# A decoder layer with a mixture of experts: expert weights in 2 MB transfers with a new row order, sample rows on four column groups

### What is the reference?

```python
h = rms_norm(x, norm1_g) * (1.0 + sc1) + sh1
proj = h @ w_in                                   # q, k, v, and the columns of the recurrent group
...                                               # attention and recurrent group
x = x + gt1 * (jnp.concatenate([attn, rw], axis=-1) @ w_out)
h2 = rms_norm(x, norm2_g) * (1.0 + sc2) + sh2
logits = h2 @ router_w + router_b                 # top 4 of 32 experts
def expert_block(args):
    e, toks = args
    gu = x_pad[toks] @ w_gu[e] + b_gu[e]
    gate = jnp.minimum(gu[:, :D_EXPERT], SWIGLU_LIMIT)
    up = jnp.clip(gu[:, D_EXPERT:], -SWIGLU_LIMIT, SWIGLU_LIMIT)
    act = (up + 1.0) * gate * jax.nn.sigmoid(gate * SWIGLU_ALPHA)
    return act @ w_down[e] + b_down[e]
```

### What was edited?

The expert weights are loaded two chunks at a time, in DMAs of 2 MB. Row p*8+k of a weight matrix now lies on partition p, so that each partition receives one contiguous piece of 16 KB (before: 8 KB, or two of 4 KB). The columns of the activations are put in the matching order by VectorE: it reads its inputs with a stride of 8 columns and writes them densely, once for the normalised rows and once per expert for the product. The router's weights take the same order. In the two projections the sample tile's 8 rows are computed in four column groups of TensorE: four matmuls of 128 columns, each to its own 32 output partitions, instead of one of 512. ScalarE then copies the four pieces back to one row range.

```diff
@@ projection, ScalarE and TensorE
-                nc.scalar.copy(qk_of(n, t)[0:r, :], m.bank[4 + u % 4][0:r, :]).then_inc(proj_copied, 1)
+                if t < NT:
+                    last = nc.scalar.copy(qk_of(n, t)[0:r, :], m.bank[4 + u % 4][0:r, :])
+                else:
+                    for j in range(4):
+                        last = nc.scalar.copy(qk_of(n, t)[0:r, j * P:(j + 1) * P], m.bank[4 + u % 4][32 * j:32 * j + r, 0:P])
+                last.then_inc(proj_copied, 1)
...
+                    for j in range(4):
+                        last = nc.tensor.matmul(m.bank[4 + u % 4][32 * j:32 * j + r, 0:P], m.ht[:, k, cols_of(t)],
+                                                w[:, k, j * P:(j + 1) * P], start=(k == 0), stop=(k == KT - 1))
@@ output projection and routing
+def in_k_order(kt):
+    return (lambda v: v.rearrange("r (p k) -> r k p", k=kt)), (lambda v: v.rearrange("r (k p) -> r k p", k=kt))
...
-            for i in range(CHUNKS):
-                load_chunk(sp, io, m, 0, i)
+            for j in range(CHUNKS // 2):
+                load_pair(sp, io, m, 0, j)
...
-            act.dma_start(rw, io["router_w"][0].rearrange("(k p) e -> p k e", p=P)).then_inc(q["consts_in"], 16)
+            act.dma_start(rw, io["router_w"][0].rearrange("(p k) e -> p k e", p=P)).then_inc(q["consts_in"], 16)
...
+                if t == NT - 1:
+                    for n in range(2):
+                        act.wait_ge(q["out_mm"], 2 * NT + n + 1)
+                        for j in range(4):
+                            last = nc.scalar.copy(m.x2[0:NB, NT, n * 512 + j * P:n * 512 + (j + 1) * P],
+                                                  m.bank[(2 * NT + n) % 4][32 * j:32 * j + NB, 0:P])
+                        last.then_inc(q["sample_out"], 1)
...
-                link(V.scalar_tensor_tensor(h2[0:r, t % 2, :], m.x2[0:r, t, :], rstd[0:r, t:t + 1], rows[0:r, 2, :],
-                                            ALU.mult, ALU.mult))
-                V.tensor_add(h2[0:r, t % 2, :], h2[0:r, t % 2, :], rows[0:r, 1, :]).then_inc(q["h2_done"], 1)
+                out = by_product(h2[0:r, t % 2, :])
+                link(V.scalar_tensor_tensor(out, by_partition(m.x2[0:r, t, :]), rstd[0:r, t:t + 1],
+                                            by_partition(rows[0:r, 2, :]), ALU.mult, ALU.mult))
+                V.tensor_add(out, out, by_partition(rows[0:r, 1, :])).then_inc(q["h2_done"], 1)
...
+                        for j in range(4):
+                            last = T.matmul(m.bank[i % 4][32 * j:32 * j + r, 0:P], m.ct[:, k, cols_of(t)],
+                                            m.w_out[n][:, k, j * P:(j + 1) * P], start=(k == 0), stop=(k == KT - 1))
@@ experts
+def load_pair(sp, io, m, e, j):
+    gu = j < GU // 2
+    rows, n = (2, 2 * D) if gu else (4, D)
+    k = rows * (j if gu else j - GU // 2)
+    src = io["moe_w_gu" if gu else "moe_w_down"][0].rearrange("e (p k) n -> e p (k n)", p=P)
+    dst = m.wring[:, 2 * j * CH:(2 * j + 2) * CH]
+    sp.dma_start(dst, src[bass.ds(e, 1), :, k * n:(k + rows) * n].rearrange("e p n -> (e p) n")).then_inc(m.pair_in[j], 16)
...
-                for i in range(GU):
-                    sp.wait_ge(q["gu_lo"], GU * b + i + 1)
-                    load_chunk(sp, io, m, e, i)
+                for j in range(GU // 2):
+                    sp.wait_ge(q["gu_lo"], GU * b + 2 * j + 2)
+                    load_pair(sp, io, m, e, j)
...
-                V.tensor_mul(up, up, sig).then_inc(q["act_done"], 1)
+                V.tensor_mul(by_product(gate), by_partition(up), by_partition(sig)).then_inc(q["act_done"], 1)
...
-                transposes(up).then_inc(q["actt_psum"], 1)
+                transposes(gate).then_inc(q["actt_psum"], 1)
```

More of the change, by code:

```diff
@@ L392, in _ @@
                 for k in range(KT):
-                    last = nc.tensor.matmul(m.bank[4 + u % 4][0:r, :], m.ht[:, k, cols_of(t)], w[:, k, :],
-                                            start=(k == 0), stop=(k == KT - 1))
+                    if t < NT:
+                        last = nc.tensor.matmul(m.bank[4 + u % 4][0:r, :], m.ht[:, k, cols_of(t)], w[:, k, :],
+                                                start=(k == 0), stop=(k == KT - 1))
+                        continue
+                    for j in range(4):
+                        last = nc.tensor.matmul(m.bank[4 + u % 4][32 * j:32 * j + r, 0:P], m.ht[:, k, cols_of(t)],
+                                                w[:, k, j * P:(j + 1) * P], start=(k == 0), stop=(k == KT - 1))
                 last.then_inc(proj_mm, 1)
@@ L1501, in mix_and_route @@
         blk_hot = a.take((NT + 1) * TOPK, 2 * BLOCKS)
-        names = ("rows_in consts_in bias_in out_mm x2_done squared ms_done root_done h2_done h2_out "
+        names = ("rows_in consts_in bias_in out_mm sample_out x2_done squared ms_done root_done h2_done h2_out "
                  "h2t_psum h2t_copied logit_mm logit_read top_done exp_done chosen_done rank_mm rank_read count_mm slots_done "
@@ L1506, in mix_and_route @@
         x_in = [sem(f"x_in{i}") for i in range(2)]
+        by_partition, by_product = in_k_order(KT)
         e_of, ob_of, blk_no, lane_no, tok_of = (route[:, 0:EXPERTS], route[:, 0:MORE], route[:, 0:BLOCKS], route[:, 0:P],
@@ L1616, in x2_tile @@
                     c = slice(n * 512, (n + 1) * 512)
-                    dve.wait_ge(q["out_mm"], 2 * t + n + 1)
-                    link(V.tensor_mul(m.x2[0:r, t, c], m.bank[(2 * t + n) % 4][0:r, :], (m.gate_row if t < NT else row_s[:, 0, :])[0:r, c]))
+                    if t < NT:
+                        dve.wait_ge(q["out_mm"], 2 * t + n + 1)
+                    else:
+                        dve.wait_ge(q["sample_out"], n + 1)
+                    link(V.tensor_mul(m.x2[0:r, t, c], m.bank[(2 * t + n) % 4][0:r, :] if t < NT else m.x2[0:r, t, c], (m.gate_row if t < NT else row_s[:, 0, :])[0:r, c]))
                     dve.wait_ge(x_in[t % 2], 16 * (t // 2 + 1))
@@ L1728, in out_tile @@
                     for k in range(KT):
-                        last = T.matmul(m.bank[i % 4][0:r, :], m.ct[:, k, cols_of(t)], m.w_out[n][:, k, :],
-                                        start=(k == 0), stop=(k == KT - 1))
+                        if t < NT:
+                            last = T.matmul(m.bank[i % 4][0:r, :], m.ct[:, k, cols_of(t)], m.w_out[n][:, k, :],
+                                            start=(k == 0), stop=(k == KT - 1))
+                            continue
+                        for j in range(4):
+                            last = T.matmul(m.bank[i % 4][32 * j:32 * j + r, 0:P], m.ct[:, k, cols_of(t)],
+                                            m.w_out[n][:, k, j * P:(j + 1) * P], start=(k == 0), stop=(k == KT - 1))
                     last.then_inc(q["out_mm"], 1)
@@ L1882, in load_dn @@
                     return
-                for i in range(DN):
-                    sp.wait_ge(q["dn_lo"], DN * b + i + 1)
-                    load_chunk(sp, io, m, e, GU + i)
+                for j in range(DN // 2):
+                    sp.wait_ge(q["dn_lo"], DN * b + 2 * j + 2)
+                    load_pair(sp, io, m, e, GU // 2 + j)
             def first(b, further):
@@ L1948, in gu_split @@
                 for i in chunks:
-                    act.wait_ge(m.chunk_in[i], 16 * (b + 1))
+                    act.wait_ge(m.pair_in[i // 2], 16 * (b + 1))
                     if i >= RING:
@@ L1958, in dn_split @@
                 for i in range(DN):
-                    act.wait_ge(m.chunk_in[GU + i], 16 * (b + 1))
+                    act.wait_ge(m.pair_in[(GU + i) // 2], 16 * (b + 1))
                     act.wait_ge(q["gu_used"], GU * (before + 2) - RING + i + 1)
@@ L2246, in program @@
         m.wout_in = [nc.alloc_semaphore(f"wout_in{i}") for i in range(3)]
-        m.chunk_in = [nc.alloc_semaphore(f"chunk_in{i}") for i in range(CHUNKS)]
+        m.pair_in = [nc.alloc_semaphore(f"pair_in{j}") for j in range(CHUNKS // 2)]
         m.x_in = [nc.alloc_semaphore(f"x_in{t}") for t in range(NT + 1)]
```

### What did one profiled run look like?

One profiled execution on the slowest core, in us unless ns is written; L12 is line 12 of the kernel. 1 busy time (PEld: TensorE's weight loads), 2 busy tenths in 40 slices (PEclk: granted clock), 3 DMA queues, 4 the chain that ended last, 5 costly groups with the idle time before them and its releaser, 6 DMA issues. The chain is left out here.

```text
span 1989.6 us, 27968 instructions
## 1 busy us (share of the span) xinstructions
PE 1763.9 (89%) x10263; PEld 1298.5 (65%) x10263; DVE 1472.0 (74%) x1331; ACT 1036.5 (52%) x923; POOL 309.1 (16%) x218
## 2 busy tenths in 40 slices
PE   4399999976697883999999999999999999999992
PEld 0044577643595442788888888788887888888871
DVE  0165344446765444899999999999999999999983
ACT  1011222243231231777777777777777777777760
POOL 0000000001400201022112121221222212222110
PEclk8699999966798995999999999999999999999996
DMA  9841311120002317899999999999999999999954
GB/s 380 333 151 40 102 49 48 70 88 27 22 5 100 100 65 289 308 373 383 379 379 372 388 386 380 383 379 381 383 378 390 380 378 381 379 387 381 376 194 159
DMA packets 113511, 523.64 MB, mean 263 GB/s; under 512 B 14120, under 2 KB 16466, under 8 KB 79368
## 3 DMA queue, kind: packets, MB, share of 16 engines
q1 hardware_dynamic: 100784, 484.72, 62.0%
q0 software_dynamic: 9360, 34.08, 6.9%
q10 hardware_dynamic: 3304, 3.95, 0.6%
HBM read 492.03 MB, written 30.65 MB: 263 GB/s over the span
## 5 line engine op out<-in xcount | busy, mean ns | idle before, releaser
L2016 DVE TENSOR_TENSOR ex_weights_lo<-weight_ring,ex_weights_hi 128x2048 fp32r<-128x2048 f32 x256 | 574.2, 2285 | 4.5 <-ACT ex_weights_hi L1954 1.2
L1954 ACT CAST ex_weights_hi<-weight_ring 128x2048 fp32r<-128x2048 f32 x256 | 487.3, 1913 | 120.2 <-PE banks L2125 91.3
L2104 PE MATMUL banks<-ex_weights_hi,ex_rows_hi_lo 128*128 128x512 f32 x2048 | 516.7, 395 | 3.3 <-ACT ex_weights_hi L1954 3.3
L2104 PEld LDWEIGHTS banks<-ex_weights_hi,ex_rows_hi_lo 128*128 128x128 f32 x2048 | 381.6, 189 | 88.0 <-issue 6.8
L2021 DVE TENSOR_TENSOR ex_weights_lo<-weight_ring,ex_weights_hi 128x2048 fp32r<-128x2048 f32 x128 | 293.2, 2295 | 52.6 <-ACT ex_weights_hi L1961 52.6
L1961 ACT CAST ex_weights_hi<-weight_ring 128x2048 fp32r<-128x2048 f32 x128 | 244.7, 1914 | 101.2 <-PE banks L2104 101.2
L2104 PE MATMUL banks<-ex_weights_lo,ex_rows_hi_lo 128*128 128x512 f32 x1024 | 276.4, 392 | 0.0
L2125 PE MATMUL banks<-ex_weights_hi,ex_rows_hi_lo 128*128 128x512 f32 x1024 | 258.5, 395 | 2.1 <-ACT ex_weights_hi L1961 2.1
L2125 PEld LDWEIGHTS banks<-ex_weights_hi,ex_rows_hi_lo 128*128 128x128 f32 x1024 | 190.6, 189 | 54.2 <-issue 13.2
L2104 PEld LDWEIGHTS banks<-ex_weights_lo,ex_rows_hi_lo 128*128 128x128 f32 x1024 | 193.4, 189 | 41.6
L2125 PE MATMUL banks<-ex_weights_lo,ex_rows_hi_lo 128*128 128x512 f32 x512 | 137.0, 389 | 0.0
(11 more groups left out here) (351 smaller groups left out, 1788.9 us busy)
## 6 DMA issues: line engine op xcount, KB each, us to landing
weight_ring<-in_moe_w_gu SPq DMA_DIRECT2D x256, 1024.0 KB, 10.9
weight_ring<-in_moe_w_down SPq DMA_DIRECT2D x128, 1024.0 KB, 10.8
weight_ring<-in_w_ada SPq DMA_DIRECT2D x8, 3072.0 KB, 30.6
weight_ring<-in_w_in SPq DMA_DIRECT2D x6, 2048.0 KB, 20.8
weight_ring<-in_cache_k SPq DMA_DIRECT2D x24, 256.0 KB, 3.1
weight_ring<-in_cache_v SPq DMA_DIRECT2D x24, 256.0 KB, 3.4
arena<-in_x_prompt SPq DMA_DIRECT2D x8, 512.0 KB, 37.0
weight_ring<-in_w_out SPq DMA_DIRECT2D x2, 2048.0 KB, 12.5
```

Source lines behind the costliest of these rows:

```text
L1954: nc.scalar.copy(hi_of(i), raw_chunk(m, i)).then_inc(q["gu_hi"], 1)
L2016: V.tensor_sub(lo_of(i), raw_chunk(m, i), plain(hi_of(i))).then_inc(q["gu_lo"], 1)
L2104: last = T.matmul(m.bank[n], x[:, i, :], w[:, n * 512:(n + 1) * 512], start=False, stop=(i == GU - 1 and w is lo))
```

### What were the times without the change?

| | before |
|---|---|
| median of 3 runs | 1990.19 us |
| profiled execution, its own time | 1991.43 us |
| its span in the trace | 1989.6 us |
| TensorE matmul busy | 1763.9 us (89%) |
| VectorE busy | 1472.0 us (74%) |
| ScalarE busy | 1036.5 us (52%) |
| moved by DMA | 523.64 MB, mean 263 GB/s |
| gate and up weights | 256 DMAs of 1024 KB, 10.9 us to landing |
| down weights | 128 DMAs of 1024 KB, 10.8 us to landing |

### What was expected?

The prediction took TensorE to set the pace in the expert stage, with the sample tile on the path. Output projection 8.5 us plus input projection 15 us gave 23.5 us, so 1966.7 us; it predicted 1967 us, between 1957 and 1977.

### Did it help?

The edit saved 0.75% of the run time.

The changed kernel takes 1974.19 us (median of 4 runs, 1970.64 to 1977.85) against 1991.17 us for the kernel before in the same comparison: a ratio of 0.9925, 95% interval 0.9902 to 0.9947. By the medians that is 17 us less. The profiled executions differ by 13.6 us in span (1989.6 and 1976.0); the one of the changed kernel was the longest of its four runs.

A forecast was written before the change was run, and what follows sets the result against it.

The forecast's parts named there:

- TensorE sets the pace of the experts: Expert stage: TensorE busy for all 400 us from 1000 to 1400 us, so 2 MB transfers change the stage by nothing.
- Eight rows cost as much as 128: Output projection: the sample tile's eight rows hold TensorE for 15.60 us, as long as a full tile of 128 rows.
- column groups run side by side: Both projections: 128-column pieces overlap; output projection's sample tile 15.60 to 5 us, three input units 7.8 to 2.7 us each.
- The output projection's gain is capped by VectorE: Routing stage, tile 3's transposes: they can start at most 9.4 us earlier, when VectorE has their input ready.
- the forecast 8.5 us: Output projection: gain from its column groups, the 9.4 us cap less about 1 us for extra ScalarE copies.
- the 1 us that the forecast set aside for ScalarE's extra copies: Output projection: copying the sample tile's column pieces back was to take about 1 us off the gain.
- The cap: Routing stage, tile 3: 738.42 - 729.02 = 9.4 us, from VectorE's times in the kernel before.
- the forecast sum of 23.5 us: Whole kernel: 8.5 us from the output projection plus 15 us from the input projection, nothing from the experts.
- The rival: Expert stage: strided product costs VectorE 3 us more per expert, 1.1 us over its room; 35 us back, 2002 us; slower 0.05.

### Why was the prediction right, and where a step missed?

The main cause of the measured 17 us is the sample tile's matmuls in four column groups. With these alone, and the weights as before, the kernel took 1971.3 us against 1992.84 us (ratio 0.9893, interval 0.9877 to 0.991). The 2 MB transfers with the new column order, alone, took 1994.45 us (ratio 1.0013, interval 0.9997 to 1.0028): they bring nothing.

- **TensorE sets the pace of the experts, so larger transfers take nothing off.** This held. TensorE was busy for 400 of 400 us before and after, no wait between 900 and 1900 us named a weight DMA, and the stage took 1159.7 us before and 1160.1 us after. The Trainium skill, "DMA: Bandwidth & Descriptors", section "Measured (HBM→SBUF, 128 partitions, SWDGE, issued from GpSimd)", shows a higher rate at 16 MB than at 1 MB (for DMAs issued another way than here); in this case the rate was 381 GB/s with 1 MB and 382 with 2 MB, since TensorE's use of the weights set it.
- **Eight rows cost as much as 128, and column groups run side by side.** This held. Before, a unit of the input projection took 7.03 us with 8 rows as with 128. A sample unit went from 7.03 to 1.93 us, a factor of 3.6 (forecast: 7.8 to 2.7). Three of them give 15.3 us, where 15 were forecast, and column groups in that projection alone brought the kernel to 1976.65 us, 16 us less (interval 11 to 22). The Trainium skill, "TensorEngine Tiling (Array Packing)", section "Theoretical Speedup", states up to four times for a dimension of 32 or less; the trace agrees with its 3.6.
- **The output projection's gain is capped by VectorE.** The mechanism held: after the change TensorE waits 2.44 us for VectorE's last operation on tile 3 before it can transpose. With the column groups in this projection alone the kernel took 1982.03 us, a ratio of 0.9956 (interval 0.9938 to 0.9974, or 5 to 12 us), in line with the forecast 8.5 us. In its trace the stretch from the sample tile's first matmul in this projection to the experts' first rows is 9.3 us shorter than before (59.2 against 68.5 us), so the 1 us that the forecast set aside for ScalarE's extra copies was not paid.
- **The cap was taken from the old operations: this step missed.** The size of this gain was the term that came out too large: in the whole change that stretch got only 3.9 us shorter (64.6 against 68.5 us). The forecast priced a strided operation at up to twice its time, but only for the product in the expert stage, where there was room for it. The same order is also written in the routing stage, right on the path the forecast had just found: the two operations that end the wait of tile 3, and the two of tile 4. In the changed kernel they took 4.15 instead of 2.55 us and 4.06 instead of 2.52 us, 3.1 us together. The whole change came out 2.9 us above the column groups alone (1974.19 and 1971.3 us). With that term the forecast sum of 23.5 us would have been 20.4, and 1970 us from 1990.19.
- **The clock behind the new wait had no term.** After TensorE's wait of 2.44 us the router's matmuls of tile 3 took 3.26 instead of 1.97 us, at a granted clock of 0.55 instead of 1.00 (between its levels of 1.2 and 2.4 GHz, so mostly the lower): 1.3 us more. With the column groups alone, in both projections, the wait was 2.50 us and these matmuls took 3.62 us; with those of the output projection alone it was 0.83 us and they took 1.97. So the shorter sample tile opened this wait, and where the wait was long, part of the gain was given back. No run changed the wait by itself.
- **The rival, a strided product that takes more than VectorE's spare time in the experts.** The rival needed 3 us more per expert; it cost 2.31 - 1.23 = 1.1 us, against 1.9 us to spare. VectorE's busy time rose by 8.9 us in 400, and TensorE waited for the product once, for 0.56 us in the first expert.

With the 1.3 us of the router's matmuls as well, and without the 1 us for the copies, the sum stays at 1970 us. The rest, up to the measured 1974.19 us, isn't tied to one step. Some of it can be the clock between the attention and the output projection: that stretch took 264.8 us after against 261.4 before, but 265.0 us also in the kernel with only the 2 MB transfers, and 259.0 us with only the input projection changed. So it came and went without regard to the change. A rest of 4 us is also smaller than the spread of the changed kernel's own four runs (7.2 us).

### What carries over to other kernels?

A matmul with few rows holds TensorE as long as one with 128 (7.03 us for 8 rows and for 128 here); look for such leftovers in stages that TensorE paces, and put their columns side by side in column groups. When a change gives an operation a new access pattern, price it at every place where it occurs, first of all where the path will run after the change. A busy DMA engine alone is no sign of a bound: here the DMAs were busy for 0.99 of the time, no wait named them, and transfers of twice the size changed nothing.

### What did the runs show of the hardware?

- Reading fp32 with a stride of 8 elements (32 bytes) slowed VectorE by a factor of 1.6 to 1.9: from 1.23 to 2.00 us where one input was strided, and from 1.23 to 2.31 us for the product with two (128x1024 elements, dense output). The Trainium skill, "SBUF — State Buffer", section "Door 1: The DMA port swizzle (why `[64,N]` ≈ `[32,N]`)", states that SBUF works in lines of 16 bytes and that each access that crosses to a new line pays; the trace agrees in that the times above rose with 32 bytes between neighbours.
- GpSimd's copy of one column of indices (128x1) took 4.85 us on average in the changed kernel and 4.59 us with only the new order, against 0.83 us before and with only the column groups. The page's rows of the kernel before and of the changed one:

```profile
L1926 POOL COPY small<-sum_idx 128x1 int32 (+1 forms) x32 | 26.6, 830 | 440.2 <-ACT ex_plain L1980 440.2
```

```profile
L1957 POOL COPY small<-sum_idx 128x1 int32 (+1 forms) x32 | 155.3, 4854 | 434.7 <-ACT ex_plain L2011 434.7
```

  It goes with the new order. In the changed kernel one such copy starts at 1137.72 us, just after VectorE began three subtractions of weights in a row (1137.29 to 1143.95), and ends at 1144.00. In the kernel before one starts at 1151.51, inside three such subtractions (1150.03 to 1156.72), and ends at 1152.36; the small GpSimd operation behind it then takes 2.13 us, against 0.19 after the change. So part of the time has moved from one operation to another: from the start of this copy to the end of the scatter behind it 8.3 us passed after the change and 6.7 before. That GpSimd is held up by VectorE there is likely, but no run tried it. The length of the expert stage did not change by it.
- For the gate and up weights a transfer of 2 MB took no longer to land than one of 1 MB (10.0 us in the median, 10.9 before, queue included); for the down weights it took 11.8 instead of 10.8 us. The packets fell from 113511 to 68584 at the same rate.
- Where TensorE had waited 2.44 and 2.50 us before the transposes of tile 3 (two kernels), the 16 records of the router's matmuls behind them took 3.26 and 3.62 us; where it had waited 0.83 us, 1.97 us.
